# Splitting the next up tile's first quarter ahead of the gate, and another order of the three partial products

### What is the reference?

```python
D_MODEL, SEQ, D_FF = 1024, 256, 2816
N_EXPERTS, TOP_K, EXPERT_FF, MOE_BLOCK = 8, 2, 3584, 128

def _swiglu(h, w_gu, w_down):
    gu = h @ w_gu
    return (jax.nn.silu(gu[..., :D_FF]) * gu[..., D_FF:]) @ w_down

# _moe_swiglu: tokens are sorted by expert into blocks of 128; then, block by block
    def expert_block(args):
        xb, e = args
        gu = xb @ w_gu[e]
        return (jax.nn.silu(gu[:, :EXPERT_FF]) * gu[:, EXPERT_FF:]) @ w_down[e]
```

### What was edited?

For the groups in the steady part of a feed-forward stage, the first quarter of up tile g+3 is split directly after the quarters of down(g), ahead of the silu (ScalarE) and of the multiply (VectorE) of group g+2; the other three quarters are split where all four were. The order of the quarters stays as it was. In the helper that makes the three products, the low activations by high weights now come last, after the high activations by low weights. TensorE's order of tiles and all waits stay.

```diff
--- before.py
+++ after.py
@@ -625,9 +625,11 @@
                 part("gu", 2, 2, 4)
                 for g in range(groups):
                     if 3 <= g + 2 < groups:
-                        part("gu", g + 2)
+                        part("gu", g + 2, 1, 4)
                     if g + 1 < groups:
                         part("dn", g)
+                    if g + 3 < groups:
+                        part("gu", g + 3, 0, 1)
                     if g + 2 < groups:
                         silu(g + 2)
                     elif g + 2 == groups:
@@ -1447,8 +1451,8 @@
             def split_product(dst, hi, lo, qn, o, first, last):
 
                 pe.matmul(dst, hi, w_hi[qn % 4][:, o:o + BANK], start=first, stop=False)
-                pe.matmul(dst, lo, w_hi[qn % 4][:, o:o + BANK], start=False, stop=False)
-                return pe.matmul(dst, hi, w_lo[qn % 4][:, o:o + BANK], start=False, stop=last)
+                pe.matmul(dst, hi, w_lo[qn % 4][:, o:o + BANK], start=False, stop=False)
+                return pe.matmul(dst, lo, w_hi[qn % 4][:, o:o + BANK], start=False, stop=last)
 
             def up_product(q0, banks, hi, lo, width, j, parts=None):
```

### What does the profiler show before the change?

One profiled execution on the slowest core, in us unless ns is written; L12 is line 12 of the kernel. 1 busy time (PEld: TensorE's weight loads), 2 busy tenths in 40 slices (PEclk: granted clock), 3 DMA queues, 4 the chain that ended last, 5 costly groups with the idle time before them and its releaser, 6 DMA issues.

```text
span 1704.6 us, 24163 instructions
## 1 busy us (share of the span) xinstructions
PE 1577.2 (93%) x8374; PEld 1203.2 (71%) x8374; DVE 1246.4 (73%) x1616; ACT 985.9 (58%) x1281; POOL 93.2 (5%) x44
## 2 busy tenths in 40 slices
PE   1598888999999969999999999999999999999997
PEld 0465656888666457777777777777777777777775
DVE  8664435544433158888888888888888888888887
ACT  2710525444322136776776776776776776776774
POOL 6000000000000001001001001001001001001000
PEclk8699899999998979999999999999999999999998
DMA  9258479445542527897887887887887897887860
GB/s 383 99 186 310 160 327 385 166 168 201 189 182 99 247 99 270 341 370 293 351 356 293 368 340 294 368 347 295 359 368 299 334 369 298 338 364 318 344 247 25
DMA packets 33873, 475.25 MB, mean 279 GB/s; under 512 B 4000, under 2 KB 4128, under 8 KB 4896
## 3 DMA queue, kind: packets, MB, share of 16 engines
q1 hardware_dynamic: 33824, 474.57, 69.9%
HBM read 473.51 MB, written 1.05 MB: 278 GB/s over the span
## 4 chain that ended last, share of the span: by engine, by line
PE 89%; DVE 5%; ACT 3%; issue 2%; DMA 1%; SPq 0%; ACTq 0%; DVEq 0%
PE psum L1449 24%; PE psum L1451 23%; PE psum L1450 23%; PE psum L1852 2%; PE psum L1415 2%; PE psum L1503 2%; PE psum L1640 2%; PE psum L1819 2%; PE psum L1690 1%; DVE hT L1367 1%; PE psum L1710 1%; PE psum L1874 1%; PE psum L1541 1%; DMA ring<-in_ffn_gu 1%; PE psum L1559 1%
## 5 line engine op out<-in xcount | busy, mean ns | idle before, releaser
L1035 DVE TENSOR_TENSOR w_lo<-ring,w_hi 128x1024 fp32r<-128x1024 f32 x738 | 878.9, 1242 | 151.9 <-ACT w_hi L537 129.8
L537 ACT ACTIVATE w_hi<-ring 128x1024 fp32r<-128x1024 f32 x754 | 762.4, 1064 | 171.6 <-PE psum L1451 160.2
L1449 PE MATMUL psum<-w_hi,xe_hi 128*128 128x512 f32 x896 | 368.0, 411 | 13.0 <-DVE w_lo L1035 6.8
L1450 PE MATMUL psum<-w_hi,xe_lo 128*128 128x512 f32 x896 | 355.1, 396 | 0.0
L1451 PE MATMUL psum<-w_lo,xe_hi 128*128 128x512 f32 x896 | 355.0, 396 | 0.0
L1449 PEld LDWEIGHTS psum<-w_hi,xe_hi 128*128 128x128 f32 x896 | 168.8, 188 | 90.4 <-DVE w_lo L1035 46.2
L1451 PEld LDWEIGHTS psum<-w_lo,xe_hi 128*128 128x128 f32 x896 | 168.9, 189 | 40.6
L1450 PEld LDWEIGHTS psum<-w_hi,xe_lo 128*128 128x128 f32 x896 | 169.1, 189 | 35.1
L1449 PE MATMUL psum<-w_hi,e_hi 128*128 128x512 f32 x448 | 185.6, 414 | 0.0
L607 ACT ACTIVATE work<-psum 128x256 f32<-128x256 f32 x134 | 50.4, 384 | 232.2 <-PE psum L1451 232.2
L1451 PE MATMUL psum<-w_lo,e_hi 128*128 128x512 f32 x448 | 177.7, 397 | 0.0
(11 more groups left out here) (328 smaller groups left out, 1482.2 us busy)
## 6 DMA issues: line engine op xcount, KB each, us to landing
ring<-in_e_gu SPq DMA_DIRECT2D x112, 2048.0 KB, 9.1
ring<-in_e_dn SPq DMA_DIRECT2D x56, 2048.0 KB, 7.8
ring<-in_ada SPq DMA_DIRECT2D x28, 2048.0 KB, 8.7
ring<-in_ffn_gu SPq DMA_DIRECT2D x11, 2048.0 KB, 13.1
ring<-in_ffn_dn SPq DMA_DIRECT2D x5, 2048.0 KB, 7.9
ring<-in_w_out SPq DMA_DIRECT2D x4, 2048.0 KB, 8.7
ring<-in_w_in SPq DMA_DIRECT2D x2, 2048.0 KB, 15.2
ring<-in_wo SPq DMA_DIRECT2D x2, 2048.0 KB, 10.9
```

What stands on the lines that cost most here:

```text
L537: act.activation(w_hi[qn % 4][:, :], tile(n, i * QUARTER, QUARTER), ACT.Copy).then_inc(S("w_hi"), 1)
L1035: ins = dve.tensor_tensor(w_lo[qn % 4][:, :], tile(n, i * QUARTER, QUARTER), w_hi[qn % 4][:, :], ALU.subtract)
L1449: pe.matmul(dst, hi, w_hi[qn % 4][:, o:o + BANK], start=first, stop=False)
L1450: pe.matmul(dst, lo, w_hi[qn % 4][:, o:o + BANK], start=False, stop=False)
```

### How long did it take before?

| what | value |
|---|---|
| median of 3 runs | 1706.01 us (1700.67 to 1708.52) |
| profiled execution, own time | 1706.49 us |
| its span | 1704.6 us |
| TensorE products busy | 1577.2 us (93%) |
| TensorE weight loads busy | 1203.2 us (71%) |
| VectorE busy | 1246.4 us (73%) |
| ScalarE busy | 985.9 us (58%) |
| mean granted TensorE clock | 0.964 of full speed |
| chain that ended last | PE 89%, DVE 5%, ACT 3%, issue 2%, DMA 1% |
| DMA | 475.25 MB, mean 279 GB/s |

### Faster or slower?

New time over old: 1.0196, so slower.

The changed kernel took 1739.22 us (median of 4 runs, 1734.65 to 1744.67) against 1705.1 us for the kernel before beside it: 1.0196 times as long, 95% interval 1.0171 to 1.022. Its profiled execution took 1738.89 us with a span of 1737.1 us. The forecast was 1688 us.

A forecast was written before the change was run, and what follows sets the result against it. TensorE was taken to set the pace in the experts' stage, losing about 0.2 us per column group. Removing 88 such losses gave 1706 - 18 = 1688 us, range 1682 to 1701 us.

The forecast's parts named there:

- The mended border: Experts' down-to-up tile borders: splitting the up tile's first quarter about 2 us earlier removes 88 x 0.2 = 18 us.
- What the change adds: Experts' groups: VectorE's gate and up multiply comes some 0.8 us later, needed by no product within the group; no added work.
- The strongest other side: Experts' groups: VectorE late with remaining quarters, new 0.3 us wait replaces 0.2, about 1715 us; chance of slower 0.04.
- The order of the products: TensorE's three products: reordering should cost nothing, as all three already wait for both halves.
- the dense layer: First dense layer, outside the experts' stage: has no such wait for the low half, so it gives nothing.

### Why was the prediction wrong?

**The mended border: right, in size too.** The forecast said that the low half of an up tile's first quarter came late at 88 borders, that each cost 0.2 us, and that splitting it earlier would save 18 us. With the order changed and the added wait left out, the kernel took 1688.48 us against 1707.65 us, 19 us less, and the late-half waits fell from 104 to 16, by 88. An expert went from 131.07 to 128.73 us, 2.34 us less, against 11 x 0.2 = 2.2 us forecast.

**What the change adds: this step failed.** The forecast's price for the change was the multiply of gate and up values, made later by one moved subtraction. It put ScalarE's instructions at nothing, and so did the account of the change that it rests on, by which all waits stayed. Splitting an up tile in two calls makes the helper wait for its load twice, 11 times per expert, which is 11 instructions more in a loop that ScalarE goes through eight times. These waits are met and cost next to nothing where they stand (the kernel that has them all, with its loop moved by 24 instructions, took 1686.3 us). But with them in the loop, at the place where the loop came to lie, ScalarE stood idle for 5.1 to 6.0 us at each of the seven returns to its head, and five packets of instructions came with each, where the kernel before had neither. This is the main cause of the measured outcome, 51 us, shown in three ways:

- With the second wait alone left out of the changed kernel, it took 1688.5 us instead of 1739.2 us. The difference is 51 us, with both changes of order still there.
- With the waits alone put into the kernel before, at the same place in the code and with nothing reordered, it took 1749.6 us instead of 1707.7 us.
- With the changed kernel whole, and 24 idle instructions put ahead of the loop, it took 1686.3 us. With 128 or 256 put there it took 1734.1 and 1736.0 us.

The instruction packets go with the time: 15 and 16 in the runs without the stall, 53 to 56 in those with it. From 760 to 1600 us, within the loop, the kernel after has 34 and the kernel before none, and two of them come in the 5.3 us ahead of the first work of each of the seven returns. That the packets are ScalarE's code is inferred from this, as the profile doesn't say whose code a packet holds. What makes a place bad is not shown by any run.

**How the stall costs 7 us an expert.** Among the waits the profile shows it only as "issue", time in which an engine waits for nothing that is recorded. At the third return ScalarE stands 5.41 us ahead of its first work of a new turn and 1.77 us more after the first split. Each expert's first split is on the path, since TensorE has finished the last expert's products and nothing else is ready. TensorE stands still 5.1 us. Its granted clock had been 1.00; when it starts again it is 0.50, and 12 product steps take 5.1 us instead of 2.8, another 2.3 us. That makes 7.4 us by this one passage; the loop's period says 135.71 - 128.73 = 7.0 us on average. (These are the distances of the starts of a turn in the changed kernel and in the one without the second wait.) Seven times 7.0 is 49 us, and the stretch behind the last start of a turn is 1.8 us longer (151.1 against 149.3 us), which together are the 51 measured. 51 lost less 19 gained is 32 us, where the medians are 34 us apart; the other 2.5 us lie between the two medians of the kernel before (1705.1 and 1707.65 us) with which the two were compared.

**The strongest other side: the right direction, the wrong reason.** The forecast's way to a slower kernel was VectorE coming late with the other quarters, 0.3 us per group, 1715 us. VectorE's multiply does come later (in most groups of the changed kernel it starts 0.84 to 0.90 us after the start of the silu that it needs, in some 1.0 to 1.6 us, where it was mostly 0.42, so about 0.5 us later as against 0.8 forecast), but between the passages no product waits for it, and the 1688 us without the stall show that it costs nothing. The chance of 0.04 for a slower kernel was too small, as it rested on this way alone.

**The order of the products and the dense layer: right.** Both were forecast to give nothing. The order of the products alone gave a ratio of 0.9995 (0.9983 to 1.0007). The experts begin at 635.5 us before and at 636.0 us after, so what lies ahead of them, the dense layer included, gave and took no more than 0.5 us.

**The places.** The packets of q14, the instruction queue that has the added ones, are of 8 KB (0.43 MB in 53). With 24, 128 and 256 instructions more ahead of the loop (waits already met), q14 brought 2, 2 and 3 packets from 560 to 592 us, where ScalarE makes these waits, against 1 in the changed kernel. The other instruction queue, q8, brought 34 over the whole of every run. So a packet holds about 128 of ScalarE's instructions: an estimate from the two packets more that 256 instructions brought there. The stall's being there at the changed kernel's place and at 128 and 256 instructions further, and not at 24, agrees with such a step. By count, a loop of 257 instructions has parts in three such pieces wherever it begins, and one of 268 in three or four, by its place. That the fourth piece brings the stall would fit the runs, but none shows it, and how far a loop can move or grow before it stalls wasn't measured. VectorE's expert loop has 279 instructions in the compiled program and stood at one place in all runs. From 760 to 1600 us the list of its waits has no "issue", in the kernel before or in the one after, so the length alone doesn't foretell a stall there either.

### What carries over to other kernels?

Count the instructions that an edit adds on every engine, the waits and register operations among them, above all inside a runtime loop. When a change is slower than its mechanism allows, compare the executed instructions and the packets of the instruction queues of the two pages first (here 96 and 38 more), and look for "issue" ahead of the first line of a loop. The loop that came to lie badly here was mended either by taking the added instructions out (1688 us) or by moving it by 24 instructions (1686 us).

### What did the runs show of the hardware?

- At each return of a loop of 268 instructions that lay badly ScalarE stood idle for 5.1 to 6.3 us ahead of its first work, and mostly for 0.5 to 1.8 us once more after its first split. In the changed kernel five instruction packets of 8 KB came with each of the seven returns, and none at the returns of the kernel before.
- The same loop 24 instructions further had no such stretch, and 128 and 256 instructions further it had them again.
- TensorE's pause of 5.1 us at the third return was followed by about 5 us at a granted clock of 0.50, where 12 product steps took 5.1 us instead of 2.8, so that the pause cost 2.3 us more than it lasted.
